# Cross-attention through two products formed once per sequence, with memory tiles and a fourth weight slot

## The diff under test

For each head the scores are (h Wq_h) K_h^T = h (Wq_h K_h^T), and the output is (P_h V_h) Wo_h = P_h (V_h Wo_h). The kernel after forms the two products in brackets once for each sequence, in the memory stage (jobs wk and vw, two matmuls to a bank, 32 banks each), writes them to memory as eight slabs of 1 MB, and loads them for each group where it loaded the query and output weights. The jobs xq (64 matmuls of 512 columns in a group) and the old xs and xv (16 each) are gone; the new xs has 64. The four memory tiles are loaded ahead, each to a place of its own in buffers that are not yet in use. From the second group on, the buffer of the memory keys is a fourth weight slot. The query weights are transposed on the host. The reload of the residual rows is split into tiles 0 and 1 before the next projection, and 2 and 3 as before.

```diff
+        slot = self.ring[0]
+        self.ring = self.ring[1:] + [slot]
+        self.landed[slot] += 16
+        self.slot.append((slot, self.holds[slot]))
+        self.arrival.append(self.landed[slot])
+        self.holds[slot] = n
         uses = self.uses.get(key, 0)
         self.uses[key] = uses + 1
-        if name == "w_xkv":
+        if name in ("w_xkv", "w_xqT", "w_xo"):
             self.slabs.append((key, -1, False))
             return n
         row = self.known.setdefault(key, len(self.known))
+        if name in ("wk", "vw"):
+            self.slabs.append((key, row, False))
+            return n
...
         row = self.known.setdefault(key, len(self.known))
+        if name in ("wk", "vw"):
+            self.slabs.append((key, row, False))
+            return n
...
-    def memory_kv(slot, between):
+    def memory_products(slot, between):
+
 
         hn = P.n_of("norm2")
-        for c in range(4):
-            w = P.slab("w_xkv", c * 512)
+        calls = iter(range(100))
+
+        def halves(kind, w, n, **kw):
+            P.add(kind, bank=P.pool(), w=w, **kw)
+            P.release(P.jobs[-1].b, (kind + (".act" if n % 2 == 0 else ".dve"), n // 2 + 1))
+
+        def project(kind, c0):
+            w = P.slab("w_xkv", c0)
             for cb in range(4):
-                if c < 2:
-                    P.add("kx", bank=P.pool(), frees=("kx.act",) if cb % 2 == 0 else ("kx.dve",), w=w, c=c * 4 + cb, xn=hn)
-                    n, kind = P.n_of("kx"), "kx"
-                else:
-                    P.add("vx", bank=P.pool(), w=w, t=cb, c=c - 2)
-                    n, kind = P.n_of("vx"), "vx"
-                P.release(P.jobs[-1].b, (kind + (".act" if cb % 2 == 0 else ".dve"), (n + 1) // 2))
+                halves(kind, w, P.n_of(kind), c=c0 // 512 % 2 * 4 + cb, xn=hn)
                 slot(1, 1)
-                between(c * 4 + cb)
-        P.add("kvsave")
+                between(next(calls))
+
+        def keys(hp):
+            w = P.slab("w_xqT", hp)
+            for k in range(8):
+                for h in range(2):
+                    halves("wk", w, P.n_of("wk"), c=hp, t=k, h=h)
+                slot(0.5, 0.5)
+            P.add("keepwk", c=hp)
+
+        def values(c):
+            w = P.slab("w_xo", c * 512)
+            for s in range(2):
+                for k in range(8):
+                    halves("vw", w, P.n_of("vw"), c=c, t=k, s=s)
+                    if k % 2:
+                        slot(0.5, 0.5)
+                P.add("keepvw", c=c, s=s)
+
+        project("kx", 0)
+        project("kx", 512)
+        keys(0)
+        project("vx", 1024)
+        keys(1)
+        project("vx", 1536)
+        values(0)
+        values(1)
...
-        w = P.slab("w_xq", 0)
-
-        def xq(h):
+        w = P.slab("wk", (b["s"], 0))
+
+        def xs(h):
             hn = P.n_of("norm2")
-            for c2 in range(2):
-                P.add("xq", bank=P.pool(), frees=("xq.act",), w=w, h=h, c=c2, xn=hn if h == 0 else 0, **b)
+            for mt in range(2):
+                P.add("xs", bank=P.pool(), frees=("xs.act",), w=w, h=h, c=mt, xn=hn if h == 0 else 0, **b)
                 slot(1, 1)
 
         if late:
-            early = [P.add("xa", bank=P.pool(), w=w, c=c2, xn=P.n_of("norm2"), **b) for c2 in range(2)]
+            early = [P.add("xa", bank=P.pool(), w=w, c=mt, xn=P.n_of("norm2"), **b) for mt in range(2)]
             norm2(1, HC, 3)
             for j in early:
-                P.add("xq", w=w, c=j.c, b=j.b, xn=P.n_of("norm2"), col=384, **b)
-                P.release(j.b, ("xq.act", P.n_of("xq")))
+                P.add("xs", w=w, c=j.c, b=j.b, xn=P.n_of("norm2"), col=384, **b)
+                P.release(j.b, ("xs.act", P.n_of("xs")))
         else:
-            xq(0)
+            xs(0)
         slot(0.5, 0)
         for h in range(4):
-            for mt in range(2):
-                P.add("xs", bank=P.pool(), frees=("xs.act",), h=h, c=mt, **b)
             if h + 1 < 4:
                 if h + 1 == 2:
-                    w = P.slab("w_xq", 512)
-                xq(h + 1)
+                    w = P.slab("wk", (b["s"], 1))
+                xs(h + 1)
             else:
                 slot(2, 1)
             P.add("xl", bank=P.pool(), frees=("xln.act",), h=h, **b)
-            for c2 in range(2):
-                P.add("xv", bank=P.pool(), frees=("xv.dve",), h=h, c=c2, **b)
...
+    def xload(gi, *tiles):
+        if gi < ngrp - 1:
+            for t in tiles:
+                P.add("xload", s=gi // NG, g=gi % NG, t=t)
+
     def last_fin(ci):
         P.add("fin", s=ci // NG, g=ci % NG, t=TT - 1)
-        if ci + 1 < ngrp - 1:
-            P.add("xload", s=(ci + 1) // NG, g=(ci + 1) % NG)
+        xload(ci + 1, 2, 3)
...
+            if i >= 2:
+                xload(i - 1, 0, 1)
             steps = project_qkv(i, f.slot if i == 1 else nothing)
             next(steps)
+            if i == 0:
+                P.add("memload")
...
+                P.add("ones")
+                P.ring = [3] + P.ring
...
+            norm1("mem", 0, 0, 0, "m0")
+            norm1("mem", 0, 0, 1, "m1")
+            waits = [0, None, 1, None, 2, None, 3]
 
         def between():
             t = waits.pop(0) if waits else None
             if t is not None:
                 norm2(1 if ci >= 0 else 3, HC, t)
+                if ci < 0 and t < 2:
+                    norm1("mem", 1, 0, t, ("m2", "px")[t])
...
+        kmT = sb("kmT", [128, 8, 2 * MEM], BF16)
+        vmT = big
+
+        def slot_of(w):
+            slot = P.slot[w][0]
+            return kmT[:, :, :] if slot == 3 else wsl[:, slot]
+
+        keep_AB = VA[:, :, :, :].rearrange("p a h d -> p (a h d)")[:, 3072:11264].rearrange("p (s k c) -> p s k c", s=2, c=512)
+        keep_vw = {(0, 0): keep_AB[:, 0], (0, 1): keep_AB[:, 1], (1, 0): kmT[:, :, :], (1, 1): keep_AB[:, 0]}
+        PTx = sb("PTx", [128, 4, G], BF16)
+        px = PTx
...
+                elif j.kind == "wk":
+                    if j.n == 0:
+                        e.wait_ge(S["kx.act"], 4)
+                        e.wait_ge(S["kx.dve"], 4)
+                    wT = wk.rearrange("p a b -> p (a b)").rearrange("p (k d) -> p k d", d=D)
+                    for c2 in range(2):
+                        i = e.matmul(bank[:, :], wT[:, 2 * j.h + c2, tsl], kmT[:, 4 * j.c + 2 * j.h + c2, :],
+                                     start=c2 == 0, stop=c2 == 1)
+                    i.then_inc(S["wk.pe"], 1)
+                elif j.kind == "vw":
+                    if j.n == 0:
+                        e.wait_ge(S["vx.act"], 4)
+                        e.wait_ge(S["vx.dve"], 4)
+                    m0 = j.s * MEM + j.t % 2 * 128
+                    for c2 in range(2):
+                        k = j.t // 2 * 2 + c2
+                        i = e.matmul(bank[:, :], vmT[:, k, m0:m0 + 128], wk[:, k, :], start=c2 == 0, stop=c2 == 1)
+                    i.then_inc(S["vw.pe"], 1)
...
+                elif j.kind == "wk" and j.n % 2 == 0:
+                    if j.n == 16:
+                        e.wait_ge(S["keepA"], 16)
+                        e.wait_ge(S["keepB"], 16)
+                    e.wait_ge(S["wk.pe"], j.n + 1)
+                    e.copy(keep_AB[:, :, j.t, j.h * MEM:(j.h + 1) * MEM],
+                           bank[:, :].rearrange("p (s m) -> p s m", s=2)).then_inc(S["wk.act"], 1)
+                elif j.kind == "vw" and j.n % 2 == 0:
+                    if j.n == 0:
+                        e.wait_ge(S["keepA"], 32)
+                        e.wait_ge(S["keepB"], 32)
+                    if j.n == 24:
+                        e.wait_ge(S["keepA"], 48)
+                    e.wait_ge(S["vw.pe"], j.n + 1)
+                    e.copy(keep_vw[j.c, j.s][:, j.t, :], bank[:, :]).then_inc(S["vw.act"], 1)
                 elif j.kind == "xs":
                     e.wait_ge(S["xs.pe"], j.n + 1)
-                    e.activation(PTx[:, j.c, :], bank[:, :], AF.Exp).then_inc(S["xs.act"], 1)
+                    if j.n >= 4:
+                        e.wait_ge(S["xp.dve"], j.n - 3)
+                    e.activation(PTx[:, j.n % 4, :], bank[:, :], AF.Exp, scale=1.0 / 16).then_inc(S["xs.act"], 1)
...
+                elif j.kind == "xl":
+                    e.wait_ge(S["xl.act"], j.n + 1)
+                    for mt in range(2):
+                        e.tensor_tensor(big[:, 2 * j.h + mt, :], PTx[:, (2 * j.n + mt) % 4, :], rlx[:, :],
+                                        ALU.mult).then_inc(S["xp.dve"], 1)
...
+                elif j.kind == "memload":
+                    e.wait_ge(S["qp.pe"], 1)
+                    for m, buf in enumerate(("m0", "m1", "m2", "px")):
+                        src = mem_d[m // 2, m % 2 * 128:(m % 2 + 1) * 128, :]
+                        e.dma_start(out=tile_in[buf], in_=src).then_inc(S[buf], 16)
...
+                elif j.kind == "keepwk":
+                    e.wait_ge(S["wk.act"], 8 * (j.c + 1))
+                    e.wait_ge(S["wk.dve"], 8 * (j.c + 1))
```

(77 more changed lines are left out.)

143 lines of the change are left out of this document (68 added, 75 removed).

## What the kernel has to compute

```python
h = rms_norm(x, norm_xattn[l])
m = rms_norm(mem, norm_mem[l])
qx = (h @ w_xq[l]).reshape(B, T, X_HEADS, X_HEAD_DIM)          # 4 heads of 256
kx, vx = jnp.split(m @ w_xkv[l], 2, axis=-1)
kx = kx.reshape(B, M, X_HEADS, X_HEAD_DIM)                     # M = 256
vx = vx.reshape(B, M, X_HEADS, X_HEAD_DIM)
s = jnp.einsum('bthd,bmhd->bhtm', qx, kx).astype(jnp.float32) * (X_HEAD_DIM ** -0.5)
p = jax.nn.softmax(s, axis=-1).astype(vx.dtype)
ox = jnp.einsum('bhtm,bmhd->bthd', p, vx).reshape(B, T, D_MODEL)
x = x + ox @ w_xo[l]
```

## Where the time went without the edit

| | |
|---|---|
| median of 3 runs (lowest, highest) | 2481.25 us (2261.4, 2570.3) |
| the profiled execution, its own time | 2257.16 us |
| its span on the core shown | 2255.6 us |
| spans of the 8 cores | 2225.9 to 2255.6 us |
| granted TensorE clock of the cores | 0.979 to 0.986 of full speed |
| PE busy | 2073.2 us (92%) |
| DVE busy | 1091.6 us (48%) |
| ACT busy | 1046.8 us (46%) |
| the chain that ended last, by engine | PE 72%, DMA 9%, ACT 7%, DVE 6%, issue 6% |
| PE busy from 100 to 150 us, DMA share there | 35.25 us, 0.44 |
| PE busy from 150 to 200 us, DMA share there | 37.22 us, 0.96 |
| PE busy from 600 to 900 us, DMA share there | 291.38 us, 0.55 |

### Its profile

How to read it: one execution, slowest core, us unless ns; L and a number is a source line. 1 busy time by engine, 2 the same in 40 slices (tenths; PEclk the granted TensorE clock), 3 DMA queues, 4 the chain that set the end, 5 groups by cost and what they waited for, 6 DMA issues and landing times.

```text
span 2255.6 us, 36324 instructions; the slowest of 8 cores (2225.9 to 2255.6 us)
## 1 busy us (share of the span) xinstructions
PE 2073.2 (92%) x10702; PEld 994.9 (44%) x10912; DVE 1091.6 (48%) x2074; ACT 1046.8 (46%) x2233; POOL 148.0 (7%) x243
## 2 busy tenths in 40 slices
PE   5787899879999999999999998999999999999898
PEld 2343344434444444444444444444454444444443
DVE  4464255542655535455455535555355534445433
ACT  3442544326554375553543354444655536545412
POOL 2000001000000000000000000000000000000000
PEclk9999999989999999999999999999999999999999
DMA  9768979986577623335343532336233452334343
GB/s 185 121 106 141 177 129 179 180 232 170 133 184 191 204 75 122 117 125 189 110 156 133 210 114 101 128 133 218 76 122 131 158 176 73 129 113 141 112 151 131
DMA packets 100341, 325.65 MB, mean 144 GB/s; under 512 B 7400, under 2 KB 61048, under 8 KB 73792
## 3 DMA queue, kind: packets, MB, share of 16 engines
q0 software_dynamic: 80784, 239.43, 41.4%
q1 hardware_dynamic: 19376, 83.89, 10.4%
HBM read 330.70 MB, written 47.19 MB: 168 GB/s over the span
## 4 chain that ended last, share of the span: by engine, by line
PE 72%; DMA 9%; ACT 7%; DVE 6%; issue 6%; ACTq 0%; DVEq 0%; POOL 0%; SPq 0%; POOLq 0%
PE pbank L829 18%; PE pbank L821 16%; PE pbank L661 8%; PE pbank L699 4%; PE pbank L773 4%; PE pbank L781 4%; PE pbank L707 4%; PE pbank L813 4%; PE pbank L665 3%; DMA sb_wsl<-w_in 3%; PE pbank L655 1%; DMA sb_wsl<-wcopy 1%; DMA sb_wsl<-w_out 1%; ACT sb_xn L854 1%; DVE sb_hAC L1006 1%
## 5 line engine op out<-in xcount | busy, mean ns | idle before, releaser
L897 ACT ACTIVATE sb_PT<-pbank 128x512 bf16<-128x512 f32 (+3 forms) x640 | 327.2, 534 | 415.1 <-DVE pbank L1060 333.3
L821 PE MATMUL pbank<-sb_hAC,sb_wsl 128*128 128x512 bf16 (+2 forms) x2200 | 476.5, 362 | 14.0 <-DVE sb_hAC L1006 6.1
L829 PE MATMUL pbank<-sb_wsl,sb_big 128*128 128x512 bf16 x2000 | 471.4, 380 | 12.9 <-DVE sb_big L1146 5.6
L821 PEld LDWEIGHTS pbank<-sb_hAC,sb_wsl 128*128 128x128 bf16 x2240 | 209.6, 98 | 240.8 <-issue 23.4
L829 PEld LDWEIGHTS pbank<-sb_wsl,sb_big 128*128 128x128 bf16 x2048 | 197.8, 98 | 246.2 <-issue 21.7
L1133 DVE SCALAR_TENSOR_TENSOR sb_x<-pbank,sb_stat,sb_x 128x512 f32<-128x512 f32 x256 | 191.2, 749 | 163.0 <-PE pbank L829 159.9
L1146 DVE TENSOR_TENSOR sb_big<-sb_rtmp 128x512 bf16<-128x512 bf16 x256 | 108.7, 425 | 302.0 <-ACT sb_rtmp L957 301.5
L661 PE MATMUL pbank<-sb_hAC,sb_wsl 128*128 128x512 bf16 x999 | 232.4, 387 | 7.7 <-DMA sb_wsl<-w_in 3.1
L957 ACT ACTIVATE sb_rtmp<-pbank 128x512 bf16<-128x512 f32 x256 | 152.2, 597 | 176.5 <-PE pbank L821 170.2
L699 PE MATMUL pbank<-sb_QTx,sb_KTx 73*128 73x512 bf16 (+3 forms) x640 | 223.2, 351 | 10.2 <-ACT sb_glrT L883 7.3
L707 PE MATMUL pbank<-sb_PT,sb_VA 128*128 128x512 bf16 (+3 forms) x608 | 210.1, 348 | 0.8 <-ACT sb_PT L897 0.3
(11 more groups left out here) (138 smaller groups left out, 1983.0 us busy)
## 6 DMA issues: line engine op xcount, KB each, us to landing
sb_wsl<-wcopy POOLq DMA_DIRECT2D x176, 1024.0 KB, 5.4
wcopy<-sb_wsl SPq DMA_DIRECT2D x28, 1024.0 KB, 7.9
out<-sb_x SPq DMA_DIRECT2D x32, 512.0 KB, 5.4
sb_wsl<-w_in POOLq DMA_DIRECT2D x15, 1024.0 KB, 18.1
sb_xt<-x SPq DMA_DIRECT2D x29, 512.0 KB, 5.1
sb_x<-x SPq DMA_DIRECT2D x28, 512.0 KB, 10.9
sb_wsl<-w_up POOLq DMA_DIRECT2D x12, 1024.0 KB, 12.3
sb_wsl<-w_down POOLq DMA_DIRECT2D x12, 1024.0 KB, 15.2
```

The costliest lines, as they stand in the source:

```text
L821: i = e.matmul(bank[:, c0:c1], wk[:, k, cb * 128:(cb + 1) * 128], hAC[:, HC, k, c0:c1], start=k == 0, stop=k == 7)
L829: i = e.matmul(bank[:, :], big[:, k, tsl], wk[:, k, :], start=k == 0, stop=k == 7)
L897: e.activation(PT[:, j.n % 4, j.c:512], bank[:, j.c:512], AF.Exp).then_inc(S["ex.act"], 1)
```

## Expected

TensorE was taken to bound the kernel. Net 76 - 34 - 8 = 34 us, plus 18 for tiles and 8 for slots, made 60 us off 2257.2 us; predicted 2200 us, range 2150 to 2245 us.

## On the chip

Change in run time: -1.3%.

The change made the kernel faster by 1.3%: the ratio of its time to that of the kernel before is 0.9874, with a 95% interval of 0.9825 to 0.9923. The profiled execution took 2232.19 us against 2257.16 us. (The medians, 2270.6 against 2371.95 us, also hold executions in which one half of the chip was granted a lower clock; the ratio leaves those out.) My 2200 us forecast a gain of 57 us; about 28 us came (17 to 39 by the interval).

A forecast was written before the change was run, and what follows sets the result against it.

The forecast's parts named there:

- What bounds the kernel: Whole kernel: TensorE bounds it, busy for 92% of the span; only the first 400 us are looser.
- The 256 removed score and value matmuls: In the groups: removing them saves 67.3 us of TensorE time and 9.0 us of idle time before them.
- The 76 us term: In the groups: removed matmuls and the idle time before them, all on TensorE, take 76 us off the end.
- 34 us of added matmuls and 8 us of stall: Memory stage: 128 new matmuls cost about 34 us; VectorE's partly hidden emptying of their banks adds 8 us of stall.
- my rival: Memory stage becomes bound by transfers, slab reads and writes, giving 2300 us; chance of slower by over 2%: 0.06.
- The memory tiles, 18 us: Transposes waiting for normalised rows, 35.6 us in all: tiles with places of their own save 18 us.
- The fourth slot, 8 us: Mixers' output projection, waiting 29.6 us for its slabs: a deeper ring of slots saves 8 us.

## Review

### Why the prediction was half right

The main cause: the products, which were to carry the gain, are worth nothing by themselves. With them alone the kernel took 2251.9 and 2254.1 us beside 2249.7 to 2252.7 us of the kernel before. They shorten the groups by 44.6 us and lengthen the memory stage, in which they are formed, by 43.6 us (medians over the cores). The measured gain of about 28 us (ratio 0.9874) is in the main the fourth weight slot, 17 to 19 us, and the memory tiles, 6 to 7 us.

- **What bounds the kernel: right.** TensorE is busy for 92% of the span in both profiles, and the score stretches shrank as its work did.
- **The 256 removed score and value matmuls, 67 us plus 9 us of waits that "come off the end": the step that failed.** The 76 us term measured 44.6 us over the groups, and 37.2 us in the cross-attention of core 2: the scores 67.8 us shorter, the second output projection behind them 30.6 us longer. Two things were wrong in it.
  - *The price of a matmul.* I took the busy time of the rows, 67.3 us or 0.263 us each. There a matmul's time runs on past the start of the next. Sixteen such matmuls in a row start 3.45 us before whatever follows them, 0.216 us each (265.00 to 268.45 us in the timeline of the kernel before), so the 256 held TensorE for 55 us, by that estimate.
  - *What those matmuls had covered.* I reasoned that whatever leaves TensorE leaves the end. Behind the last head's sum of exponentials run a logarithm, an exponential and two multiplications, and the second projection needs their result. ScalarE has the next group's attention in its queue ahead of the logarithm. In the new form TensorE reaches the projection before that chain is done, waits up to 4.7 us, and then runs at 1.2 GHz for 5.6 us more. So the waits of 9 us that were to go came back as 9.6 us more idle time than before (51.1 against 41.5 us), and the busy time fell by 46.8 us and not by 55. With the multiplication freed from that chain, and the chain's work still done, the projection's stretch fell from 195.0 to 168.5 us (164.4 before the change) and the kernel by 33 us. The trace shows the order in ScalarE's queue; moving the logarithm forward in the plan was not tried.
- **34 us of added matmuls and 8 us of stall: right as a sum, by luck.** The two make 42 us, and the stage grew by 43.6 us with the products alone. But on core 2, in the whole change, TensorE's busy time in the stage rose by 28.8 us, which is the same overpricing of a matmul, and its idle time by 17.1 us, twice what I allowed. With seven eighths of each product store gone the stage was 15.1 us shorter and the idle time was that of the kernel before, so the missing term is the eight 1 MB stores. I had named them in my rival and left them out of my sum.
- **The memory tiles, 18 us: too large.** I took half of the 35.6 us that transposes wait for normalised rows. The row's longest single wait, 15.4 us, lies at the very start, where the first rows of x are awaited, and it is still 13.6 us after the change. In the memory stage itself these waits were 10.1 us before and 11.4 us after. With the tiles put back through one tile, the memory stage started 6 us later and was no longer.
- **The fourth slot, 8 us: too small.** With three slots kept to the end the kernel lost 17 to 19 us of the gain, and the wait for the slabs of the mixers' output weights came back, 20.7 against 8.5 us. Of the 29.6 us that this projection waited for slabs before, 8.8 us lay in the first group and stayed (7.9 us after). The other 20.8 us went nearly whole, where I had counted 8. With the tiles too large by 11 and the slot too small by 10, their sum of 26 us came out near the 23 to 26 us measured, by luck again.
- **The rival, a memory stage bound by transfers and 2300 us: wrong in size.** The stage did fill with transfers (DMA share 0.92 against 0.69), but without most of the stores 30 of its 45 extra us remained, and they are the product matmuls.

The sum by the measured terms, in us: 44.6 off the groups, 43.6 onto the stage, 6 to 7 off for the tiles and 17 to 19 off for the slot give 24 to 27, against the 60 I forecast. Nearly all that is missing lies in the first term, 44.6 in place of 76.

### What to carry to other kernels

Price a removed matmul by the time from one start to the next, and not by the busy time of short runs. Then, before counting it as gained, look at what ran under it: the chain on the other engines that the next matmul needs, and what stands ahead of that chain in each engine's queue. If it was hidden only by the removed work, or by the old order of it, it comes back as a wait, and after the wait as matmuls at half clock. And where work is moved from a loop into a set-up stage, count the set-up's stores with it, since its evictions wait for them: here eight passes saved no more than one set-up cost.

### What the runs showed of the hardware

- After TensorE had idled for most of 301.2 to 307.4 us (1.45 us busy in 6.16), it was granted 0.50 of its clock for the next 5.6 us although it was busy throughout: eight 128x512 matmuls took 3.62 us instead of 1.89. Where the wait was made shorter, 2.0 us in place of 4.7, the same eight took 1.89 us. Over the eight groups the second projection was busy for 168.7 us at a granted clock of 0.81 to 1.00, and for 153.9 us at 0.93 to 1.00 with the waits shortened. The price of such a wait was well above the wait itself.
- 256 matmuls of 128x512 put into the score stretches cost 45.5 us, 0.178 us each, against 0.216 us from start to start at full rate: in a stretch with many short waits, part of the added work runs in the waits.
- The first 1 MB stores of products took 11.6 to 13.9 us in the memory stage, where the DMA engines were busy for 0.92 of the time; the 1 MB stores of weight copies took 8.0 us in the median of the whole kernel.
